# Memory attention with raw queries: the query norm moved into the exponential's scale

**Profile.** The page is one execution under the profiler, slowest core; times in us unless marked ns, Lnnn a source line. Parts: engine busy times, 40 slices in busy tenths (PEclk is TensorE's granted clock), DMA queues, the critical chain, the costliest instruction groups (busy, mean ns, idle before and its releaser), DMA issues.

```text
span 1171.4 us, 16802 instructions
## 1 busy us (share of the span) xinstructions
PE 1145.2 (98%) x6765; PEld 999.7 (85%) x6765; DVE 812.5 (69%) x881; ACT 622.3 (53%) x801; POOL 82.1 (7%) x114
## 2 busy tenths in 40 slices
PE   8999999999999999999999999999999998999997
PEld 7978898889987799999888888888777887888886
DVE  6897658756878568787548777547776747777743
ACT  7666446436478466565345444436456547444432
POOL 7101100200000000000000000002700000000000
PEclk9999999999999999999999999999999999999999
DMA  8654333334665354655655655555633534665560
GB/s 259 190 158 147 99 106 110 109 108 156 220 198 181 108 163 156 204 169 191 216 179 181 210 179 186 200 195 177 201 116 127 180 108 127 194 202 182 179 214 36
DMA packets 144420, 193.95 MB, mean 166 GB/s; under 512 B 6168, under 2 KB 121240, under 8 KB 144344
## 3 DMA queue, kind: packets, MB, share of 16 engines
q1 hardware_dynamic: 143144, 188.43, 49.7%
q0 software_dynamic: 1200, 4.46, 1.1%
HBM read 191.82 MB, written 1.05 MB: 165 GB/s over the span
## 4 chain that ended last, share of the span: by engine, by line
PE 83%; DVE 10%; ACT 4%; issue 2%; DMA 0%; DVEq 0%; ACTq 0%
PE banks L1328 23%; PE banks L1362 19%; PE banks L1310 13%; PE banks L1331 11%; DVE wlo L1920 4%; PE banks L1347 3%; PE banks L1338 2%; PE banks L1589 1%; PE banks L1477 1%; ACT whi L1649 1%; PE banks L1464 1%; PE banks L1376 1%; PE banks L1547 1%; DMA x_tok<-in_x 0%; DVE x_tok L2193 0%
## 5 line engine op out<-in xcount | busy, mean ns | idle before, releaser
L1920 DVE TENSOR_TENSOR wlo<-raw,whi 128x2048 fp32r<-128x2048 f32 (+1 forms) x178 | 406.5, 2291 | 122.5 <-ACT whi L1649 122.4
L1649 ACT ACTIVATE whi<-raw 128x2048 fp32r<-128x2048 f32 (+1 forms) x179 | 340.1, 1903 | 248.3 <-PE banks L1331 146.0
L1328 PE MATMUL banks<-xhl,whi 128*128 128x512 f32 x1232 | 396.2, 403 | 2.7 <-DVE y5l L2248 1.8
L1331 PEld LDWEIGHTS banks<-xhl,wlo 128*128 128x128 f32 x1232 | 231.4, 188 | 54.6
L1331 PE MATMUL banks<-xhl,wlo 128*128 128x256 f32 x1232 | 242.6, 278 | 0.0
L1328 PEld LDWEIGHTS banks<-xhl,whi 128*128 128x128 f32 x1232 | 188.9, 189 | 10.3 <-issue 5.6
L1310 PE MATMUL banks<-xhl,whi 128*128 128x256 f32 x912 | 165.5, 284 | 1.3 <-DVE xhl L1947 0.7
L1310 PEld LDWEIGHTS banks<-xhl,whi 128*128 128x128 f32 x912 | 142.0, 192 | 2.1 <-DVE xhl L1947 1.1
L1310 PE MATMUL banks<-xhl,wlo 128*128 128x256 f32 x456 | 129.0, 283 | 0.0
L1362 PE MATMUL banks<-whi,hh 128*128 128x512 f32 x264 | 102.9, 390 | 0.0
L1362 PE MATMUL banks<-wlo,hh 128*128 128x512 f32 x264 | 102.7, 389 | 0.0
(11 more groups left out here) (368 smaller groups left out, 1531.9 us busy)
## 6 DMA issues: line engine op xcount, KB each, us to landing
raw<-in_w_in SPq DMA_DIRECT2D x40, 1024.0 KB, 5.3
raw<-in_w_up SPq DMA_DIRECT2D x22, 1024.0 KB, 5.8
raw<-in_ffn_w_gate SPq DMA_DIRECT2D x22, 1024.0 KB, 5.3
raw<-in_ffn_w_up SPq DMA_DIRECT2D x22, 1024.0 KB, 5.3
raw<-in_ffn_w_down SPq DMA_DIRECT2D x22, 1024.0 KB, 5.0
raw<-in_w_down SPq DMA_DIRECT2D x11, 1024.0 KB, 5.6
raw<-in_w_out SPq DMA_DIRECT2D x8, 1024.0 KB, 5.2
raw<-in_xa_wkv SPq DMA_DIRECT2D x8, 1024.0 KB, 5.7
```

Source lines behind the costliest of these rows:

```text
L1328: pe.matmul(bank(b[m]), wh[:, k, m * P:(m + 1) * P], both[:, k, :, :].rearrange("p a t -> p (a t)"), start=(k == 0), stop=(k == KD - 1), s ...
L1331: ins = pe.matmul(bank(b[m])[:, 0:T], wl[:, k, m * P:(m + 1) * P], Xh[:, k, :], start=False, stop=(k == KD - 1), skip_group_check=True)
L1649: act.activation(columns(whi, c, part), columns(raw, c, part), ACT.Copy).then_inc(act_done, 1)
L1920: dve.tensor_tensor(columns(wlo, c, part), columns(raw, c, part), columns(whi, c, part), ALU.subtract).then_inc(dve_done, 1)
```

**Timings so far.**

- median of 3 runs: 1172.95 us (1172.7 to 1174.29)
- the profiled execution: 1173.07 us, of it span 1171.4 us, outside it 1.67 us
- TensorE busy: 1145.2 us, 98% of the span
- VectorE, ScalarE busy: 812.5 us (69%), 622.3 us (53%)
- granted TensorE clock: 0.998 mean

**Reference program.**

```python
def rmsnorm(x, g):
    xf = x.astype(jnp.float32)
    y = xf * lax.rsqrt(jnp.mean(xf * xf, axis=-1, keepdims=True) + EPS)
    return (y * g.astype(jnp.float32)).astype(x.dtype)

def memory_cross_attention(h, m, w_q, w_kv, q_g, k_g, w_o):
    B, S, _ = h.shape
    q = rmsnorm(heads(h @ w_q, MEM_HEADS), q_g)      # 4 heads of 128
    k, v = jnp.split(m @ w_kv, 2, axis=-1)
    k = rmsnorm(heads(k, MEM_HEADS), k_g)
    v = heads(v, MEM_HEADS)
    s = jnp.einsum("bqhd,bkhd->bhqk", q, k).astype(jnp.float32) * MEM_DIM ** -0.5
    p = jax.nn.softmax(s, axis=-1).astype(v.dtype)
    o = jnp.einsum("bhqk,bkhd->bqhd", p, v).reshape(B, S, MEM_W)
    return o @ w_o
```

**Change tried.** Five things are altered together. The gain of the queries and the factor 1/sqrt(128) are folded into the gain of the keys (`msc`). Queries are no longer normed: `q_sq` squares them, `q_sum` sums the squares with a single column of ones, so that each token's sum is one number on its own partition, and `q_r` takes the root of all 128x8 sums at once; `ex` uses this as its scale per token, and `sm` multiplies the maximum by it. The key norms mk0 and mk1 have their own tiles and banks (4 and 6). The values use banks 2 and 3, and the keys of the second memory banks 0, 1 and then 2, 3. The four transposes of the second memory are four separate links that take banks 0 and 1 in turn, and planner rules and costs for the new steps replace the old ones.

```diff
+def turn_ring(name):
+
+    return 2 if name == "mem_g_2" else 4
...
+         "q_sq": 0.66, "q_sum": 0.9, "q_r": 0.45,
...
-    vals("w_mkv", 512, "m1", "vcopy", (6, 7), to="mv")
+    vals("w_mkv", 512, "m1", "vcopy", (2, 3), to="mv")
...
-    xa_k(0, (2, 3))
-    xa_k(1, (0, 1))
+    xa_k(0, (0, 1))
+    xa_k(1, (2, 3))
...
-            return pl.ended.get(("copy", max(c for c, ch in enumerate(chunks) if ch.get("to") == "mv")), 1e9)
-        if name == "sc" and args[0] == "mem" or name == "pt" and args == ["mem", 0]:
-            return pl.ended.get(("hn_mul", "mq1" if name == "pt" else f"mq{args[1] // 2}"), 1e9)
+            return max(pl.ended.get(("q_r",), 1e9), pl.ended.get(("hn_mul", "mk1"), 1e9))
+        if name == "sc" and args == ["mem", 0]:
+            return max(pl.ended.get(("hn_mul", "mk0"), 1e9), pl.ended.get(("q_sq", 1), 1e9))
...
-    side.append(hn("mk0", "mk1"))
+    side.append(hn("mk0"))
+    side.append(hn("mk1"))
     pl.add("pool", "mem2_load")
     mm(c)
-    norm_scale("mem_g_2")
+    side.append([[("act", "q_sq", 0)]])
     mm(c + 1)
     c += 2
-    drain()
+    norm_scale("mem_g_2")
     stage[0] = "mem"
-    side.append(hn("mq0", "mq1"))
-    turn_m2 = [[lambda: norm_turn("mem_g_2", 0, "m2")]]
+    turn_m2 = [[lambda j=j: norm_turn("mem_g_2", 0, "m2", js=(j,))] for j in range(4)]
     side.append(turn_m2)
     finished[id(turn_m2)] = max(pl.ended["nd", "mem_g_2", 1], pl.ended["add", c - 1])
-    for lane in range(2):
-        side.append(heads_of("mem", [lane, lane + 2]))
+    lanes = [heads_of("mem", [lane, lane + 2]) for lane in range(2)]
+    lanes[0][0][1:1] = [("pe", "q_sum", 0), ("pe", "q_sum", 1), ("act", "q_r")]
+    side.append([[("act", "q_sq", 1)]] + lanes[0])
+    side.append(lanes[1])
...
+            def q_sum(i):
+
+                pe.wait_ge(act_done, at("q_sq", i))
+                pe.wait_ge(dve_done, at("nl", "norm_xq", KD - 1))
+                for n in range(4):
+                    o = 512 * i + n * P
+                    ins = pe.matmul(bank(5)[:, 4 * i + n:4 * i + n + 1], xv_[:, 0, o:o + P], ones[:, 0:1], start=True, stop=True)
+                ins.then_inc(pe_done, 1)
...
+            def q_r():
+
+                act.wait_ge(pe_done, at("q_sum", 1))
+                link(act.activation(q_root, bank(5)[:, 0:8], ACT.Ln, bias=eps, scale=1.0 / HD))
+                act.activation(q_root, q_root, ACT.Exp, scale=-0.5).then_inc(act_done, 1)
...
-                                         scale=f, accum_out=rs[:, t:t + 1])
+                                         scale=q_root[:, 2 * h + t:2 * h + t + 1] if kind == "mem" else f, accum_out=rs[:, t:t + 1])
...
+                dve.scalar_tensor_tensor(msc, pcolumn("mq_norm"), float(HD) ** -0.5, pcolumn("mk_norm"), ALU.mult, ALU.mult)
...
-                if FACTOR[kind] != 1.0:
+                if kind == "mem":
+                    link(ins)
+                    dve.wait_ge(act_done, at("q_r"))
+                    ins = dve.tensor_tensor(nm, nm, q_root[:, 2 * h:2 * h + 2], ALU.mult)
+                elif FACTOR[kind] != 1.0:
```

More of the change, by code:

```diff
@@ L287, in input_of @@
         to, i = {"hn_sq": (str(args[0])[:2], int(str(args[0])[2:] or 0)) if name == "hn_sq" else None,
-                 "sc": {"moba": ("qk", 2 + args[1] // 4), "xa": ("xq", args[1])}.get(args[0]) if name == "sc" else None,
+                 "q_sq": ("mq", args[0]) if name == "q_sq" else None,
+                 "sc": {"mem": ("mq", args[1] // 2), "moba": ("qk", 2 + args[1] // 4), "xa": ("xq", args[1])}.get(args[0]) if name == "sc" else None,
                  "pv": ({"moba": "bv", "fox": "fv", "mem": "mv", "xa": "xv1"}[args[0]], None) if name == "pv" else None,
@@ L570, in fill_and_turn, with norm_turn @@
             pl.add("dve", "add", c)
-    def norm_turn(name, base, into="x", beside={}):
+    def norm_turn(name, base, into="x", beside={}, js=None):
         pl.norm_base[name] = base
         for j, ks in enumerate(turns(name)):
-            pl.take(("nt", name, j), (base + j % 4,), ("nl", name, ks[-1]))
+            if js is not None and j not in js:
+                continue
+            pl.take(("nt", name, j), (base + j % turn_ring(name),), ("nl", name, ks[-1]))
             pl.add("pe", "nt", name, j)
@@ L841, in two_blocks_kernel @@
         gsc = small[:, 40:41]
+        msc, q_root = small[:, 1:2], small[:, 24:32]
         nmx = [small[:, 42:44], small[:, 44:46]]
@@ L960, in turned @@
             slot = k - turns(name)[j][0] + j // 4
-            return bank(plan.norm_base[name] + j % 4)[:, slot * T:(slot + 1) * T]
+            return bank(plan.norm_base[name] + j % turn_ring(name))[:, slot * T:(slot + 1) * T]
         def last_turn(name):
@@ L1063, in two_blocks_kernel @@
             HN[f"fk{i}"] = (fk_[:, s, :], S1, PT1, 6, pcolumn("fox_knorm"), 1.0 / HD, 1.0, None)
-            HN[f"mq{i}"] = (mq_[:, s, :], xv_[:, 0, 0:512], xv_[:, 0, 512:D], 5, pcolumn("mq_norm"), 1.0 / HD, 1.0, None)
-            HN[f"mk{i}"] = (mk_[:, s, :], S2[0], PT2[0], 4, pcolumn("mk_norm"), 1.0 / HD, 1.0, None)
+            HN[f"mk{i}"] = (mk_[:, s, :], S2[i], PT2[i], 4 + 2 * i, msc, 1.0 / HD, 1.0, None)
         HN_BEFORE = {}
-        for jobs in (("gq0", "gk0", "gq1", "gk1", "go0", "go1"), ("fq0", "fq1", "fk0", "fk1"), ("mk0", "mk1", "mq0", "mq1")):
+        for jobs in (("gq0", "gk0", "gq1", "gk1", "go0", "go1"), ("fq0", "fq1", "fk0", "fk1")):
             HN_BEFORE |= dict(zip(jobs[1:], jobs))
-        FACTOR = {"fox": 1.0, "mem": float(HD) ** -0.5, "moba": 64.0 ** -0.5, "xa": 256.0 ** -0.5}
+        FACTOR = {"fox": 1.0, "mem": 1.0, "moba": 64.0 ** -0.5, "xa": 256.0 ** -0.5}
         SLOPE = [2.0 ** (-(h + 1)) for h in range(8)]
@@ L1413, in hn_sum @@
                 pe.wait_ge(act_done, at("hn_sq", job))
-                if job == "mk0":
+                if job[:2] == "mk":
                     pe.wait_ge(dve_done, at("nl", "norm_xq", KD - 1))
@@ L1525, in sc @@
                 elif kind == "mem":
-                    pe.wait_ge(dve_done, at("hn_mul", f"mq{h // 2}"))
-                    if h == 1:
-                        pe.wait_ge(act_done, at("copy", chunk_of("mv", None)))
+                    pe.wait_ge(dve_done, at("add", chunk_of("mq", h // 2)))
+                    pe.wait_ge(dve_done, at("hn_mul", "mk0"))
+                    if h:
+                        pe.wait_ge(dve_done, at("hn_mul", "mk1"))
                 elif kind == "moba":
@@ L1553, in pt @@
                 if kind == "mem" and h == 0:
-                    pe.wait_ge(dve_done, at("hn_mul", "mq1"))
+                    pe.wait_ge(act_done, at("q_r"))
                 p = before(kind, h)
@@ L1758, in hn_r, with q_sq @@
                 act.activation(flat(rr[:]), flat(rr[:]), ACT.Exp, scale=-0.5).then_inc(act_done, 1)
+            def q_sq(i):
+                act.wait_ge(dve_done, at("add", chunk_of("mq", i)))
+                act.activation(mat(xv_[:, 0, 512 * i:512 * i + 512]), mq_[:, 2 * i:2 * i + 2, :], ACT.Square).then_inc(act_done, 1)
+            def q_r():
+                act.wait_ge(pe_done, at("q_sum", 1))
+                link(act.activation(q_root, bank(5)[:, 0:8], ACT.Ln, bias=eps, scale=1.0 / HD))
+                act.activation(q_root, q_root, ACT.Exp, scale=-0.5).then_inc(act_done, 1)
             def g_exp(t):
```

**After the run.** Change in run time: +0.49%.

The changed kernel takes 1179.85 us (median of 4 runs, 1179.69 to 1179.97), against 1173.62 us of the kernel before (4 runs, 1172.7 to 1175.91): a ratio of 1.0049, 95% interval 1.0036 to 1.0063. It is slower by half a per cent. The forecast of 1178.0 has the right sign and the right place; it is 1.85 us low.

What follows compares the result with a forecast made beforehand. ScalarE and VectorE, in their fixed order, were taken to decide when the attention ends. 1173.07 + 2.0 (chunk 51 later) + 3.0 (tail) gave 1178.1 for the profiled execution, forecast 1178.0 us; range 1174.7 to 1181.0.

Steps and rivals of the forecast that it cites:

- What bounds the kernel: Memory attention: ScalarE and VectorE, in their fixed order, decide when it is done; TensorE, 98% busy, covers most of it.
- part two: Interleaved chain on ScalarE and VectorE from `nh 0` to `ol 1`: chunk 51 starts at 400.4, 2.0 us later.
- the walk: Step-by-step times for the new order on ScalarE, VectorE and TensorE, using durations from the trace before.
- what would show the prediction right: Signs expected in the changed profile, among them waits for `y2l` near 3.4 and 1.2 us and granted clock 1.00.
- Part three: Tail from chunk 51 to chunk 52 on TensorE: 10.8 us in place of 7.8, 3.0 us more.
- rival (c): After the 3.4 us wait, two quarters of chunk 51 run at 1.2 GHz: +2.9, 1180.9 us; chance 0.09.
- The query sums: Sixteen one-column f32 passes on TensorE: 1.6 us, bounds 1.4 to 2.1, falling into 1.1 us of slack ahead of `nt 3`.
- (a): Memory attention: ScalarE and VectorE run ahead of TensorE, so alternation costs nothing; faster, 1170.5 us; chance 0.08.
- (b): Chain ends 3 us sooner, perhaps without `lo 49` ahead of `sm 0`; only the tail costs, 1174.7 us; chance 0.15.

Runs made afterwards that it cites:

- run 1: The changed kernel with 22 transposes that nobody reads on TensorE between chunks 50 and 51: 1179.59 us, ratio 1.0032 to the kernel before.
- run 6: The changed kernel with the second half of chunk 51's matmuls moved behind `pv 3`: 1180.37 us, ratio 1.0050 to the kernel before.
- run 5: The changed kernel with `ol 0` and `ol 1` moved behind `add 49` on VectorE: 1179.72 us, ratio 1.0051 to the kernel before.
- run 7: The changed kernel with the moves of both run 5 and run 6: 1179.78 us, ratio 1.0049 to the kernel before.
- run 9: The kernel of run 7 with `lo 52` also moved behind `add 50` on VectorE: 1176.24 us, ratio 1.0018 to the kernel before.
- run 11: The changed kernel run once more, unaltered: 1179.69 us.
- run 4: The kernel before with the second memory's four transposes as separate links alone, queries still normed: 1180.48 us, ratio 1.0042 to the kernel before.
- run 12: The kernel of run 6 run once more, unaltered: 1179.63 us.
- run 8: The kernel of run 3 with `add 50` moved ahead of `lo 52` and `ol 2` on VectorE: 1172.64 us, ratio 0.9985 to the kernel before.
- run 2: The changed kernel with the second memory's four transposes in one link again: 1175.41 us, ratio 1.0002 to the kernel before.
- run 3: The kernel before with raw (not normed) queries alone, its links, banks and key norms kept: 1173.48 us, ratio 0.9986 to the kernel before.
- run 10: The changed kernel with the second memory's transposes in two links of two: median 1172.71 us, ratio 0.9986 to the kernel before.

**Why the prediction was right or wrong.**

**What bounds the kernel, and part two: right, with small errors that nearly cancel.** The loss is where it was put, in the fixed orders of ScalarE and VectorE. Of the walk's steps, `nh 0` came at 367.63 (367.26), `sm 0` at 371.61 (371.35), `nh 1` at 373.82 (373.35), `lo 50` at 383.01 (382.8), the values' copy at 389.39 (388.8), `lo 51` at 392.31 (391.85), and chunk 51 at 400.94 (400.4). That is 0.2 to 0.6 late everywhere, with the 0.28 in it that was there before the walk began and that the second profile of the same program does not have. As a term, +2.56 stands against +2.0. One price in it was wrong. ScalarE's timeline, in the changed kernel:

```profile
388.16 0.57 ACT L1828 ACTIVATE S<-banks,small 128x256 f32<-128x256 f32 x1
388.62 0.19 ACT L1828 ACTIVATION_READ_ACCUMULATOR S<-banks,small 128x1 f32 x1
388.72 0.55 ACT L1828 ACTIVATE S<-banks,small 128x256 f32<-128x256 f32 x1
...
389.39 1.08 ACT L1751 ACTIVATE mv_<-banks 128x512 f32<-128x512 f32 x2
```

The exponential with a scale by column takes 0.56 us, not 0.48, and `ex` 1.23, not 1.03. I had taken 0, with +0.4 for four pairs as the upper bound; that bound was itself half of what +0.1 an exponential gives, as a pair holds two. The four pairs on the chain make 0.8. Shorter distances elsewhere in the chain gave most of it back (`nh 2` to `hi 50` 0.73 for 0.9, the copy to `hi 51` 0.97 for 1.1).

**Part three: right.** With the clock up (run 1) chunk 52 comes 10.53 us behind chunk 51, where I had 10.8, against 7.79 before: +2.74 for a predicted +3.0. The second wait for `y2l` was 1.15 us (1.2).

**The clock: the step that failed.** The last line of what would show the prediction right reads "granted clock 1.00"; rival (c), that the longer wait would not leave it there, had a chance of 0.09. It happened, in both profiles of the changed kernel, so what ran is the chain and the tail of the forecast together with the mechanism of rival (c). Its price of +2.9 was too high, as the level came back within four microseconds: 1.57. The sum that was measured is 2.56 + 2.74 + 1.57 = 6.87, which is the shift of chunk 52; the forecast had 2.0 + 3.0. What misled me is that the wait of 2.2 us before had left the clock alone in the one execution that was traced: one wait behind which the clock stays up says nothing of a longer one. The rule of the Trainium skill that I cited there ("TensorE: Matmul & The Clock Gate", Part 1, "The HAM clock gate") agrees with the traces in its direction: the low level stood behind gaps. That a gap alone does not settle it is shown by run 6, with the same 2.8 us and 1.00.

**The starting point: luck.** The sum starts at 1173.07, the traced execution of the kernel before, which is among its shortest. From there the changed kernel lost 6.8 us, and the sum had 5.0. Counted from the median of the 60 other executions, 1174.47, it lost 5.4. That this lies near the 5.0 is luck. The sum left out a fall of the clock in the changed kernel, and it started from an execution with fewer falls than most: 50 of the 60 have mean clocks below 0.998. Where the clock falls in those is not shown, as none of them has a trace; a place like the one at 858 us is the nearest guess.

**TensorE's waits: named rightly, sized too large.** Predicted 0.7 for `hn_sum mk0`, 0.5 for `nd 1`, 1.1 for `nl 3`, 1.2 for `pn 1`, 1.0 for the copy, 3.4 ahead of chunk 51; measured 0.4, 0.2, 0.4, 0.9, 0.8, 2.8. TensorE was done with chunk 50 at 398.17, not 397.0: that is 1.2 later (0.3 of it from upstream) with 1.8 less of waits on the way there, so I had counted some 2.7 us too little of its own work. That cost the forecast nothing, since others held the chain, but it flattered rivals (a) and (b), which both rest on that count.

**The query sums.** TensorE's timeline:

```profile
368.92 1.84 PE L1441 MATMUL banks<-ones,xv_ 128*128 128x1 f32 x16
```

1.71 us to the next start, for 1.6 within bounds of 1.4 to 2.1; hidden, as predicted.

**The rivals.** (a), that the alternation costs nothing, is false for four links, yet nearly describes two: there TensorE waits 1.7 us in all, and the mark is 1.7 us earlier than before. (b) fell: `lo 49` did stand ahead of `sm 0`, and the chain was not shorter.

**What to carry to other kernels.**

Cutting a step into links is not free on engines that run a fixed order: each link lets other work in between, and here four links cost 7 us at the mark where two gained 1.7. When TensorE waits for a step, look at what long step stands ahead of it in its producer's queue, and count how many wanted steps are behind that one: moving one of them ahead (runs 5 and 7) only hands the wait on, moving the long step (run 9) removes it. Price a longer gap on TensorE at both clock levels, and look for the clock in windows of a microsecond, as the page's slices do not show it.

**What the runs showed of the hardware.**

- The granted clock of TensorE fell to 0.50 behind a wait of 2.77 us (and of 2.76 in run 11), and came back within 4 us of steady matmuls (1.57 us lost). It fell within one of 4.7 us and came back after six microseconds of matmuls (run 4), and it fell behind two of 0.7 and 1.2 with a little work between (runs 1 and 5). It stayed at 1.00 behind 2.2 (before), 2.3 (one link), 2.45 (runs 5 and 7) and 2.8 (runs 6 and 12), and behind the same two of 0.7 and 1.15 in the changed kernel. Behind one wait of 1.8 us in an unaltered part it stayed up before and in run 8 and fell in runs 2, 3 and 10. The length of the last wait does not sort these.
- Filling a gap with matmuls that nobody reads kept the clock up behind it (matmuls 0.23 and not 0.43 us apart) and moved the fall to the next gap.
- A scale by column makes an exponential of 128x256 out of PSUM 0.08 us longer (0.56 against 0.48), and the pair 0.2.
- Sixteen f32 passes of one column behind full weights take 1.71 us, 0.107 each: no less than a whole 128x128 transpose (eight take 0.83 us to the next start in run 10, from 370.91 to 371.74, 0.104 each).
